# Late modulations in half chunks with two accumulators, and another order of POOL's weight splits, in a two-layer diffusion block

**Profiler page.** The page is one execution under the profiler, slowest core; times in us unless marked ns, Lnnn a source line. Parts: engine busy times, 40 slices in busy tenths (PEclk is TensorE's granted clock), DMA queues, the critical chain, the costliest instruction groups (busy, mean ns, idle before and its releaser), DMA issues. The chain is left out here.

```text
span 1826.0 us, 27770 instructions
## 1 busy us (share of the span) xinstructions
PE 1696.6 (93%) x11035; PEld 1250.6 (68%) x11035; DVE 932.8 (51%) x1651; ACT 661.9 (36%) x1218; POOL 786.2 (43%) x575
## 2 busy tenths in 40 slices
PE   7999988977989999999999999997887899999998
PEld 3688877866856578665876687786776545646646
DVE  4445499894367851676226344456995412022112
ACT  3212268774143210333013113225875254053140
POOL 2244345553614443244523343543333556457463
PEclk9999999999989999999999999998999899999999
DMA  9344452313124522355316032434103224334222
GB/s 314 55 109 118 105 130 77 92 44 84 32 78 130 163 69 70 115 162 185 92 47 201 27 73 58 115 84 106 28 1 82 70 70 126 82 87 114 77 81 81
DMA packets 306030, 174.98 MB, mean 96 GB/s; under 512 B 87390, under 2 KB 293102, under 8 KB 305902
## 3 DMA queue, kind: packets, MB, share of 16 engines
q1 hardware_dynamic: 284686, 143.70, 30.1%
q10 hardware_dynamic: 21216, 29.51, 4.8%
HBM read 159.04 MB, written 2.83 MB: 89 GB/s over the span
## 5 line engine op out<-in xcount | busy, mean ns | idle before, releaser
L874 PE MATMUL acc<-act,pair_w 128*128 128x512 f16 x3168 | 590.0, 348 | 7.3 <-DVE act L1562 6.8
L874 PEld LDWEIGHTS acc<-act,pair_w 128*128 128x128 f16 x3168 | 312.3, 100 | 272.3 <-issue 16.3
L874 PE MATMUL acc<-act,split_w 128*128 128x512 f32 (+1 forms) x1920 | 384.4, 359 | 13.8 <-POOL split_w L655 5.1
L874 PEld LDWEIGHTS acc<-act,split_w 128*128 128x128 f32 x1920 | 311.3, 192 | 69.9 <-POOL split_w L655 6.2
L652 POOL TENSOR_SCALAR split_w<-raw_w 128x1024 fp32r<-128x1024 f32 (+1 forms) x120 | 126.7, 1056 | 456.0 <-PE acc L874 349.4
L874 PE MATMUL acc<-hidden,split_w 128*128 128x512 f32 (+1 forms) x1584 | 310.2, 358 | 6.0 <-POOL split_w L655 6.0
L874 PEld LDWEIGHTS acc<-hidden,split_w 128*128 128x128 f32 x1584 | 262.2, 189 | 52.2 <-POOL split_w L655 6.8
L655 POOL TENSOR_TENSOR split_w<-raw_w,split_w 128x1024 fp32r<-128x1024 f32 (+1 forms) x120 | 282.5, 2355 | 10.0
L752 POOL TENSOR_SCALAR pair_raw<-pair_raw,weight_scale 128x1024 f32<-128x1024 f32 x88 | 102.4, 1164 | 369.2 <-ACT pair_w L1421 369.2
L1587 DVE SCALAR_TENSOR_TENSOR x_t<-acc,mod,x_t 128x512 f32<-128x512 f32 x96 | 60.6, 659 | 288.6 <-PE acc L874 288.6
L755 POOL TENSOR_TENSOR pair_w<-pair_raw,pair_w 128x1024 f16<-128x1024 f32 x88 | 189.6, 2155 | 7.3
(11 more groups left out here) (189 smaller groups left out, 1902.8 us busy)
## 6 DMA issues: line engine op xcount, KB each, us to landing
pair_raw<-in_w_gate SPq DMA_DIRECT2D x44, 512.0 KB, 4.0
pair_raw<-in_w_up SPq DMA_DIRECT2D x44, 512.0 KB, 5.4
raw_w<-in_w_in SPq DMA_DIRECT2D x64, 256.0 KB, 3.7
raw_w<-in_w_down SPq DMA_DIRECT2D x32, 512.0 KB, 4.2
mod_chunk<-in_w_mod ACTq DMA_DIRECT2D x8, 2048.0 KB, 8.1
raw_w<-in_w_mod SPq DMA_DIRECT2D x24, 512.0 KB, 4.2
mod_chunk<-in_w_mod ACTq DMA_DIRECT2D x12, 1024.0 KB, 5.2
mod_start<-in_w_mod SPq DMA_DIRECT2D x8, 1024.0 KB, 11.9
```

Of the source, the lines that this page charges most:

```text
L874: mm = pe.matmul(acc[slot][:, a:b], weights[:, part == 2, k, :], moving[:, part == 1, k, a:b], start=(k == 0 and part == 0), stop=(k == n ...
```

**Timings so far.**

| what | value |
|---|---|
| median of 3 runs | 1827.02 us (1826.34 to 1830.2) |
| profiled execution | 1827.81 us, span 1826.0 us |
| mean granted TensorE clock | 0.970 |
| PE busy | 1696.6 us (93%) |
| DVE, ACT, POOL busy | 932.8 us (51%), 661.9 us (36%), 786.2 us (43%) |
| FFN of layer 0, from its first pair to its last down unit | about 514 to 1087 us |
| FFN of layer 1 | about 1453 to 1816 us |

**Reference program.**

```python
sh_a, sc_a, ga_a, sh_f, sc_f, ga_f = jnp.split((silu_c @ w_mod + b_mod)[:, None, :], 6, axis=-1)   # latent tokens
tsh_a, ..., tga_f = jnp.split(silu_ct @ w_mod + b_mod, 6, axis=-1)                                 # context tokens
x = x + ga_a * (o @ w_out)
x = x + ga_f * swiglu(modulate(rms_norm(x, g_ffn), sh_f, sc_f), w_gate, w_up, w_down)
```

**Change tried.** The 20 late steps are laid on pairs 0 to 21 without pairs 6 and 14 (`LATE_AT`). A step's chunk is loaded in halves of 256 columns (`LATE_HALVES`: one half for a step of two streams, two halves for one of one stream) into two buffers in turn; the buffers take the room of the old one. ACT issues the first half ahead of its wait for gate f, the second behind silu f, each when the half two before it is used up (`mod_half`). DVE adds in instructions of 128 x 256 throughout, 16 per step, into one of two accumulators. PE sums a step two pairs later; the last two steps are summed behind units 1 and 3 of the last down projection, and their biases and layer 1's gains follow behind residuals 2 and 4. PE also waits for the bias of the step before. POOL takes all out-projection units first and then pairs 0 and 1; at a chunk's end it takes unit 0, the next chunk's first pair, unit 1, first half of its second pair, unit 2, second half, units 3 to 7. SP's loads of the down weights and of the next two pairs follow the same order. The other parts are as they were.

```diff
+LATE_HALVES = [(i, h) for i, late in enumerate(LATE) for h in range(late[2] // 2)]
+LATE_AT = [f for f in range(FT) if f not in (6, 14)]
-LATE_STEPS = [KT * streams for *_, streams in LATE]
+LATE_STEPS = [KT * 2] * len(LATE)
...
-        mod_chunk = place("mod_chunk", [P, 8, 4 * P], F32, b0 + 49152)
-        mod_acc = place("mod_acc", [P, 4 * P], F32, c0 + 6144)
+        mod_chunk = [place(f"mod_chunk{i}", [P, 8, 2 * P], F32, b0 + 49152 + i * 8192) for i in range(2)]
+        mod_acc = [place(f"mod_acc{i}", [P, 4 * P], F32, c0 + 6144 + i * 2048) for i in range(2)]
...
-                    load_down(ch, 0)
-                    load_down(ch, 1)
-                    if f0 + n < FT:
-                        load_pair(f0 + n)
-                        load_pair(f0 + n + 1)
-                    for j in range(2, KT):
+                    for j in range(KT):
                         load_down(ch, j)
+                        if j < 2 and f0 + n < FT:
+                            load_pair(f0 + n + j)
...
                 for j in range(0 if l == 0 else 2, KT):
                     split(u_out(l) + j, 8)
-                    if j in (4, 5):
-                        split_pair(0, j - 4)
+                split_pair(0, 0)
+                split_pair(0, 1)
                 split_pair(1, 0)
                 split_pair(1, 1)
...
                     for j in range(KT):
                         split(u_down(l, ch) + j, n)
-                        if j in (1, 3) and f0 + n < FT:
-                            split_pair(f0 + n + j // 2, 0)
-                            split_pair(f0 + n + j // 2, 1)
+                        if f0 + n == FT:
+                            continue
+                        if j == 0:
+                            split_pair(f0 + n, 0)
+                            split_pair(f0 + n, 1)
+                        if j in (1, 2):
+                            split_pair(f0 + n + 1, j - 1)
...
+                        if i:
+                            pe.wait_ge(mod_late, i)
...
-                        if l == 0 and 0 <= f - 1 < len(LATE):
-                            late_modulation(f - 1)
+                        if l == 0 and f - 2 in LATE_AT:
+                            late_modulation(LATE_AT.index(f - 2))
...
                         dense(u % 2, split_w[u % 2], n, hidden, width(l), hidden_tile)
+                        if l == 0 and ch == len(CHUNKS) - 1 and j in (1, 3):
+                            late_modulation(len(LATE) - 2 + j // 2)
...
+                def late_chunk(i, part):
+                    for h, (which, half) in enumerate(LATE_HALVES):
+                        if which != i or half != part:
+                            continue
+                        ll, m = LATE[i][0], LATE[i][1] + 2 * half
+                        if h >= 2:
+                            sc.wait_ge(mod_half, h - 1)
+                        sc.dma_start(mod_chunk[h % 2][:, :, :],
+                                     w_mod[ll, :, P * m:P * (m + 2)].rearrange("(k p) n -> p k n", p=P)
+                                     ).then_inc(mod_chunk_in[h % 2], 16)
...
+                        if l == 0 and f in LATE_AT:
+                            late_chunk(LATE_AT.index(f), 0)
                         sc.wait_ge(unit_done, u_pair(l, f, 0) + 1)
...
-                        if l == 0 and f < len(LATE):
...
-                            if f:
-                                sc.wait_ge(mod_step, sum(LATE_STEPS[:f]))
-                            sc.dma_start(mod_chunk[:, :, 0:tiles * P],
...
+                        if l == 0 and f in LATE_AT:
+                            late_chunk(LATE_AT.index(f), 1)
...
+                        if i >= 2:
+                            ve.wait_ge(mod_sum, i - 1)
+                        for h, (which, half) in enumerate(LATE_HALVES):
+                            if which != i:
+                                continue
+                            ve.wait_ge(mod_chunk_in[h % 2], 16 * (h // 2 + 1))
+                            for k in range(KT):
+                                for b in range(streams):
...
+                                    at_ = (b + half) * 2 * P
+                                    kw = dict(out=mod_acc[i % 2][:, at_:at_ + 2 * P], in0=mod_chunk[h % 2][:, k, :],
+                                              scalar=silu_c[:, b * KT + k:b * KT + k + 1])
...
+                            ve.wait_ge(mod_step, step + 1)
+                            ve.sem_inc(mod_half, 1)
...
+                            if j in (2, 4):
+                                add_late(len(LATE) - 3 + j // 2)
+                            if j == 4:
+                                ve.wait_ge(mod_late, len(LATE))
+                                gains(1, 0)
+                                gains(1, 1)
```

More of the change, by code:

```diff
@@ L336, in trunk @@
         mod_start_done, mod_rows_ready, mod_first = sem("mod_start_done"), sem("mod_rows_ready"), sem("mod_first")
-        mod_chunk_in, mod_step, mod_sum, mod_late = sem("mod_chunk_in"), sem("mod_step"), sem("mod_sum"), sem("mod_late")
+        mod_chunk_in = [sem(f"mod_chunk_in{i}") for i in range(2)]
+        mod_half, mod_step, mod_sum, mod_late = sem("mod_half"), sem("mod_step"), sem("mod_sum"), sem("mod_late")
         vecs_in = sem("vecs_in")
@@ L1140, in late_modulation @@
                                 at_ = (b * tiles + a) * P
-                                mm = pe.matmul(small[:, streams * a + b:streams * a + b + 1], mod_acc[:, at_:at_ + P],
+                                mm = pe.matmul(small[:, streams * a + b:streams * a + b + 1], mod_acc[i % 2][:, at_:at_ + P],
                                                ones[:, 0:1], start=True, stop=True)
@@ L1869, in late_modulation @@
                     def late_modulation(i):
[L1871 to L1878, removed]
-                                kw = dict(out=mod_acc[:, b * tiles * P:(b + 1) * tiles * P], in0=mod_chunk[:, k, 0:tiles * P],
-                                          scalar=silu_c[:, b * KT + k:b * KT + k + 1])
-                                if k == 0:
-                                    s = ve.tensor_scalar(kw["out"], kw["in0"], kw["scalar"], None, ALU.mult)
-                                else:
-                                    s = ve.scalar_tensor_tensor(**kw, in1=kw["out"], op0=ALU.mult, op1=ALU.add)
-                                s.then_inc(mod_step, 1)
+                        streams = LATE[i][3]
@@ new lines, in late_modulation @@
+                        if i >= 2:
[6 more added lines that the diff above has]
+                                for b in range(streams):
+                                    step = sum(LATE_STEPS[:i]) + KT * half + streams * k + b
+                                    if k:
+                                        ve.wait_ge(mod_step, step - streams + 1)
+                                    at_ = (b + half) * 2 * P
+                                    kw = dict(out=mod_acc[i % 2][:, at_:at_ + 2 * P], in0=mod_chunk[h % 2][:, k, :],
+                                              scalar=silu_c[:, b * KT + k:b * KT + k + 1])
+                                    if k == 0:
+                                        s = ve.tensor_scalar(kw["out"], kw["in0"], kw["scalar"], None, ALU.mult)
+                                    else:
+                                        s = ve.scalar_tensor_tensor(**kw, in1=kw["out"], op0=ALU.mult, op1=ALU.add)
+                                    s.then_inc(mod_step, 1)
+                            ve.wait_ge(mod_step, step + 1)
+                            ve.sem_inc(mod_half, 1)
@@ L1887, in _ @@
                     for f in range(f0, f0 + n):
                         product(f)
-                        if l == 0 and 1 <= f <= len(LATE):
-                            add_late(f - 1)
-                        if l == 0 and f < len(LATE):
-                            late_modulation(f)
+                        if l == 0 and f - 2 in LATE_AT:
+                            add_late(LATE_AT.index(f - 2))
+                        if l == 0 and f in LATE_AT:
+                            late_modulation(LATE_AT.index(f))
@@ L1893, in _ @@
                     if l == 0 and ch == 0:
                         ve.wait_ge(mod_late, N_LATE_GATE)
-                    if l == 0 and ch == len(CHUNKS) - 1:
-                        ve.wait_ge(mod_late, len(LATE))
-                        gains(1, 0)
-                        gains(1, 1)
                     if ch == len(CHUNKS) - 1 and l < DEPTH - 1:
```

3 lines of the change are left out of this document (removed).

**Effect.** New time over old: 0.9855, so faster.

The changed kernel takes 1800.7 us, the median of four runs (1798.48 to 1802.4), beside 1826.68 us for the kernel before in the same comparison: a ratio of 0.9855, 95% interval 0.9836 to 0.9874. The profiled execution took 1802.4 us (span 1800.6, mean granted clock 0.978, before 0.970).

What follows compares the result with a forecast made beforehand. PE, busy 93% of the span, was taken to bound the kernel, with time won only where it idles or runs at the lower clock. 33.1 us removed less 7.8 given back made 25.3, forecasting 1801.7 us, range 1793 to 1813.

Steps and rivals of the forecast that it cites:

- Late sums, 17.2 us: Layer 0, ahead of pairs 7, 15 and 21: PE's three waits and the slow clock behind them all go, 17.2 us.
- Half chunks at nothing: Loads of the late steps: 1 MB halves land in 5.2 us, issued half a pair or more ahead, so no cost.
- Narrow adds at 0.52: DVE's late steps: a dependent 256-column add takes 0.52 us, so a one-stream step takes 15.9 of a pair's 16.6 us.
- Rival C: Slower: one-stream steps outrun their pairs; all gain gone from 1.03 us per add, near 1831 at 1.1; chance 0.05.
- Chunk ends: Layer 0, third down units behind pairs 7, 15, 21: residuals late by 0.7, 1.8 and 0.9 us, 3.4 given back.
- rival B: Waits move to the three chunk ends, 3 us each plus lost clock: 16.3 us come back, 1814.6 us; chance 0.20.
- clock 1.00 there: Sign of being right: full clock at layer 0's third down units, which wait only a little for a residual.
- one add per POOL instruction: DVE's late steps: beside each POOL instruction of about 1.76 us DVE gets one add in; the rest run at 0.40.
- Out-projections, 1.4 and 5.5 us: With POOL taking units first, PE's waits for split weights go: 1.4 us in layer 0, 5.5 in layer 1.
- Layer 1's down projections, 9.0 us less 4.4: First two down projections: old waits go, 9.0 us; new waits of 0.9 and 1.3 us each time give back 4.4.
- Sum: Whole kernel: 33.1 us removed, 7.8 given back, 25.3 us gained, for a median of 1801.7 us.

Runs made afterwards that it cites:

- the run with whole chunks: Kernel before plus two accumulators, sums two pairs later and POOL's second-pair halves behind units 2 and 4; whole chunks, wide adds, no pair left out: 1809.06 us, 0.991.
- the late part alone: The changed kernel with POOL's and SP's order as in the kernel before: 1811.62 us, 0.9913 of the kernel before.

**Why the prediction was right, step by step.**

- **Late sums, 17.2 us: right.** No wait of theirs is left and the pairs behind them take 15.76 us. The later sum alone does it; without it, half chunks and pairs left out leave 6.0 us of waits.
- **Half chunks at nothing: right.** As a cost they don't show (5.3 us each, under cover). What they may be worth was not in the prediction: with POOL's best order whole chunks, wide adds and a step on every pair together cost 17.5 us.
- **Narrow adds at 0.52: right**, 0.516 measured. The steps don't pile up: product 14 is 2.2 us late, PE waits for none of them. Rival C is out.
- **Chunk ends, 3.4 us forecast, 4.8 measured, and spread otherwise.** Pair 7: 0.7 forecast, none measured. Pair 21: 0.9 forecast, 0.1 measured. Pair 15: 1.8 forecast, 2.87 measured, and 4.7 with the clock behind it: from 849.88 to 921.53 are 71.65 us, where an unbroken projection takes 66.65 (66.81 less the 0.16 by which it overlaps what follows) and 0.3 more here, since the two units ahead of the wait ran at the slower of two paces (last section). The step ended 19.6 us behind the pair instead of 18.6. Here rival B came true, at one end of three; "clock 1.00 there" failed. The prediction's rule that a wait of over two microseconds costs the clock too and a short one only itself fits this end and layer 1, and does not hold in general (last section).
- Behind pair 15 one add per POOL instruction held: four adds beside the four instructions from 858.78. The missing microsecond is that these took 7.2 us instead of 6.8 and began 0.3 later, and that the split of unit 3, at 867.25, fell on one more add, which the forecast had left out. Behind pair 7 that pace was wrong: the adds ran through and POOL's split waited for them (3.12 instead of 1.05 us, and 2.96 when the kernel ran again). The Trainium skill ("SBUF — State Buffer", section "SBUF: two separate sides") says that whichever of the two starts first has the shared pair of ports for its whole instruction. One add per POOL instruction agrees with that; a split that waits some 2 us, as long as five adds of 0.40, does not follow from it, and in the run with whole chunks the same kind of adds let a split in at once, at 1.21 us. What decides the turn stays open.
- **Out-projections, 1.4 and 5.5 us: right.** Neither waits, and layer 1's first pair waits for the normalisation (2.48 us), not for POOL.
- **Layer 1's down projections, 9.0 us less 4.4: right in mechanism and nearly in size.** The scale waited beside the split, and waits of 0.74 and 1.05 us came where 0.9 and 1.3 were forecast. From 1519.02 to 1565.06 are 46.04 us, unbroken (1513.16 to 1556.78) 43.62: 2.4 per projection, 4.8 in both.
- **Sum.** 33.1 less 4.8 and 4.8 is 23.5; the spans differ by 25.4, the forecast was 25.3. That they agree so closely is in part luck. Layer 0's second down projection ran at another pace than before (68.08 us there, last section), which gives 1.0 us. Parts that the change does not touch moved as well: layer 0's out-projection starts 2.9 us later than before (444.65 and 441.80), and layer 1's attention is 1.3 us shorter. When the changed kernel ran again, the gain was 20.9 us (1824.93 less 1804.05).
- **The two halves of the change don't add.** Each alone gives 16 to 17 us (1827.92 less 1811.62 and 1811.14), both together 26.0: the late sums' waits are removed by either part in some measure, since POOL's order alone already shortens them, and the wait of 2.87 us for the residual behind pair 15 comes with POOL's new order (the late part alone has none).

**What to carry to other kernels.**

Where two engines' instructions take turns, count those of the one that fall on the other's, and then ask who wants the late result and when: a further pair hid all of 4 us, a chunk's end let 2.9 through. Reordering a helper engine by the order of use is not yet enough; look for a place where its work lies beside nothing, here one or two units later, which won another 9 to 15 us in the medians with one line, 10.6 of them where the waits had been. And price a wait together with the clock behind it, and not by its length alone: the wait of 2.87 us cost 1.8 us more in one execution and 2.9 in another, and shorter and longer ones went either way.

**What the runs showed that was not expected.**

The length of a wait does not tell what the clock does behind it. Waits of 1.68 and 1.70 us left it at 1.00, and so did one of 2.24; behind one of 1.77 us it was 0.73, and behind one of only 1.20 us it was 0.61, although the same wait (1.21) left it at 1.00 when that kernel ran again. The stretches behind 1.77 us (the later sum alone), 1.20 us and 2.24 us (POOL's order alone):

```profile
870.60:877.00 6.40, 6.40 (x27) 5.51 (x28) 0.93 (x2) 0.00 (x0) 6.32 (x4) 0.73 0.27 82
```

```profile
853.80:858.20 4.40, 4.40 (x18) 3.79 (x18) 1.62 (x7) 2.92 (x3) 2.24 (x2) 0.61 0.94 326
...
1009.60:1016.00 6.40, 6.40 (x41) 3.81 (x39) 1.03 (x2) 0.74 (x1) 0.00 (x0) 1.00 0.00 0
```

A wait of 3.00 us in layer 1, with the later sum alone, left the four units behind it at the length of unbroken ones (22.03 in the earlier trace rows, where such a wait stretched them to 23.43):

```profile
1682.04 22.05 PE L874 MATMUL acc<-hidden,split_w 128*128 128x512 f32 x96 [3.00 <-POOL split_w L655]
```

Units of the down projection run at one of two paces with the clock at 1.00, 66.81 or 68.09 us for eight (8.32 or 8.48 each). In the kernel before the first projection of layer 0 had the one and the second the other:

```profile
657.65 66.81 PE L874 MATMUL acc<-hidden,split_w 128*128 128x512 f32 x384
...
864.49 68.08 PE L874 MATMUL acc<-hidden,split_w 128*128 128x512 f32 x384
```

The changed kernel's first projection had 66.81 in one execution and 68.09 in another, while its undisturbed pairs took 15.76 in both. The pace can also change inside a projection, as in the changed kernel's second: two units took 17.21 us ahead of the wait, and the last five units behind it went at the faster pace. Nothing in the trace says why; it moves a run by up to 1.3 us per projection and is part of the scatter.
